# Splitting an expert-row gather into a per-head U gather and a per-token V gather of the previous tile

## The chip, the cores and the metric

The kernel runs on one core of one Trainium2 chip. The metric is the device time of one execution in microseconds (us), the median over several runs. The engines are named as the profile names them: PE (TensorE matmul), PEld (its weight load), DVE (VectorE), ACT (ScalarE), POOL (GpSimd) and SP (SyncE). All data is float32.

## The reference, cut to what matters

One layer of a diffusion backbone on 128 context tokens and 1024 latent tokens with 1024 features: a modulation vector, a token mixer (short convolution and a bidirectional mLSTM), then PEER, a mixture of 16384 one-row experts, and a final norm. The change touches PEER and the final norm only. For every token, 8 heads each choose 16 experts; a chosen expert `e` adds its row `v_tab[e]` with a weight that depends on the dot product of the token with its row `u_tab[e]`:

```python
v1, i1 = lax.top_k(s1, 16); v2, i2 = lax.top_k(s2, 16)
cand = (v1[..., :, None] + v2[..., None, :]).reshape(T, 8, 256)
vs, flat = lax.top_k(cand, 16)
e = take(i1, flat // 16) * 128 + take(i2, flat % 16)
gate = jax.nn.softmax(vs, axis=-1)
a = jnp.einsum('td,thkd->thk', xb, u_tab[e])
w = gate * jax.nn.gelu(a, approximate=False)
return jnp.einsum('thk,thkd->td', w, v_tab[e])
```

So 128 tokens fetch 128 x 128 rows of U and as many of V, 4 KB each: 128 MiB for a tile of 128 tokens, 1152 MiB for the 9 tiles.

## The kernel before, in words

Three stages follow one another: `modulation_stage`, `mixer_stage` and `peer_stage`. The first two are not changed. `peer_stage` goes over NT = 9 tiles of 128 tokens, tokens on partitions. A tile has PH = 8 units (heads) of UNIT = 16 steps. Tables U and V lie side by side in one table `uv` of 8 KB rows.

- **POOL** (L979 to L992): for each step, one indirect DMA fetches for each of the 128 tokens the 8 KB row of its k-th expert into slot `k % 8` of the ring `uv` (1 MiB per slot, 8 slots). Steps go in pairs (GROUP = 2): ahead of a pair POOL waits until the experts are chosen and until the matmuls of the pair that last used the slots are done (`summed`), and runs a tiny add on itself (L54, `carry_wait`).
- **DVE** (L1241 to L1282): for each step a dot product of the U half with the token (`tensor_tensor_reduce`, L1250, profile name CUSTOM_DVE_ANT_0); after each pair `weigh` (L1202). After pairs 2, 3 and 4 of a unit it chooses the next unit's experts in three parts (`choose_halves` L1134, `choose_sums` L1152, `choose_experts` L1173). In unit 5 it prepares the next tile (`residual`, `modulate`). After a tile it waits for the last matmul, and adds, norms and scales the tile (L1268 to L1281); only then comes the next tile's first dot.
- **ACT** (L1107 to L1130): for each pair the gelu (L1112) and, for each step, a 128x128 diagonal matrix of weights (L1117).
- **PE** (L1050 to L1072): for each step two matmuls, diagonal times the V half, into the two banks of `acc` (L1062); in between the next unit's query (L1003) and scores (L1014), quarters of the next tile's output projection (L1026) and its transpose (L1039).
- **SP** loads the next tile's inputs and stores the result, four transfers of 512 KB a tile.

The engines run their own instruction streams in program order and meet at semaphores; the order is written out by hand.

Of the kernel before, what the change touches and what calls it, by code (L numbers as in the profile page):

```python
# [5 lines left out]
ALU = mybir.AluOpType  # L21
# [5 lines left out]
P = 128  # L27
# [836 lines left out]
def peer_stage(nc, ctx, t, ident, wo, gfin, wo_in, started):  # L864
    RING = 8
    DIAG = 2
    UNIT = TOPK
    GROUP = 2
    GROUPS = UNIT // GROUP


    CHOOSE_AFTER, SOFTEN_AFTER = (2, 3, 4), 5
    TAKE_AFTER = 3


    MIX_UNITS, MIX_AFTER = (1, 2, 3, 4), 5
    NEXT_UNIT, RESIDUAL_AFTER, MODULATE_AFTER = 5, 5, 7
    TURN_UNIT, TURN_AFTER = 6, 3
    with ExitStack() as own:
# [11 lines left out]
        uv = sb("uv", [P, RING, 2 * D])  # L891
        h2, h2T, x1 = sb("h2", [P, D]), sb("h2T", [P, KC, P]), sb("x1", [P, D])

        next_x, next_h = sb("next_x", [P, D]), sb("next_h", [P, D])
        cat = next_h[:].rearrange("p (k n) -> p k n", k=KC)

        gate1, gain, shift = sb("gate1", [P, D]), sb("gain2", [P, D]), sb("shift2", [P, D])
        gate2 = sb("gate2", [P, D])

        g2, gate1_c, gain_c, shift_c = uv[:, 0, 0:D], uv[:, 0, D:], uv[:, 1, 0:D], uv[:, 1, D:]  # L900
# [3 lines left out]

# [8 lines left out]

        expert = sb("expert", [P, 2, TOPK], U32)
        low = sb("neg_best", [P, 1])
        ex, z, rz = sb("ex", [P, 2, TOPK]), sb("z", [P, 2]), sb("rz", [P, 2])
        dot, gelu, wt = sb("dot", [P, 2, TOPK]), sb("gelu", [P, 2, TOPK]), sb("wt", [P, 2, TOPK])
        diag = sb("diag", [P, DIAG, P])
        st, next_st = sb("p_st", [P, 4]), sb("next_st", [P, 4])
        acc, ps_q, ps_s = psum("acc", [P, 2 * BANK]), psum("ps_q", [P, 2, P]), psum("ps_s", [P, 2, KEYS])  # L920
        mix, ps_t = psum("mix", [P, 2 * BANK]), psum("ps_t", [P, 2 * BANK])
# [6 lines left out]
        rows_in = [sem(f"rows_in{s}") for s in range(RING)]  # L928
# [3 lines left out]
        diagonal, summed = sem("diagonal"), sem("summed")  # L932
        acc_read = sem("acc_read")
        p_meansq, p_rooted, y_ready, y_out = sem("p_meansq"), sem("p_rooted"), sem("y_ready"), sem("y_out")
        carried = sem("p_carried")
        U_T = PH * UNIT
        G_T = PH * GROUPS

        with nc.Block() as block:
            @block.sync  # L940
            def _(sp):
# [11 lines left out]
                with sp.Fori(0, NT) as i:  # L953

                    sp.wait_ge(acc_read, i + 1)
                    sp.dma_start(gate2[:], t["mod"][(i + 7) // 8, 5 * D:6 * D].partition_broadcast(P))\
                        .then_inc(gate2_in, 16)


                    after = (i + 2) * (NT - 1) // NT  # L960
                    sp.wait_ge(handed, i + 1)
                    sp.dma_start(next_x[:], t["x"][after]).then_inc(x_in, 16)
                    sp.wait_ge(turned, i + 1)
                    sp.dma_start(cat, t["cat"][after]).then_inc(cat_in, 16)
                    sp.wait_ge(y_ready, i + 1)
                    sp.dma_start(t["y"][i], x1[:]).then_inc(y_out, 16)
                sp.wait_ge(y_out, 16 + 16 * NT)

            @block.gpsimd
            def _(pool):  # L970
                nc.gpsimd.iota(iota[:], pattern=[[1, TOPK]], base=0, channel_multiplier=0,  # L971
                               allow_small_or_imprecise_dtypes=True)

                nc.gpsimd.memset(t["junk"][:, 0:1], 0.0).then_inc(carried, 1)
                nc.gpsimd.memset(t["junk"][:, 1:2], 0.0).then_inc(summed, RING)
                pool.drain()
                nc.gpsimd.memset(t["junk"][:, 2:3], 0.0).then_inc(y_out, 16)
                nc.gpsimd.memset(t["junk"][:, 3:4], 0.0).then_inc(acc_read, 1)
                with pool.Fori(0, NT) as i:  # L979
                    for h in range(PH):  # L980
                        for k in range(UNIT):
                            if k % GROUP == 0:

                                pool.wait_ge(chosen, i * PH + (h + 1))
                                pool.wait_ge(carried, i * G_T + (h * GROUPS + k // GROUP + 1))
# [3 lines left out]
                            nc.gpsimd.indirect_dma_start(  # L989
                                out=uv[:, k % RING, :], out_offset=None, in_=t["uv"],  # L990
                                in_offset=bass.IndirectOffsetOnAxis(ap=expert[:, h % 2, k:k + 1], axis=0),
                            ).then_inc(rows_in[k % RING], 16)  # L992

            @block.tensor
            def _(pe):
                def query(i, h):

                    if h in (0, PH):
                        pe.wait_ge(h2T_ready, i + (1 if h == 0 else 2))
                    c = h % PH  # L1000
                    for half in range(2):
                        for k in range(KC):
                            last = nc.tensor.matmul(ps_q[:, half, :], wq[:, k, (2 * c + half) * P:(2 * c + half + 1) * P],  # L1003
                                                    h2T[:, k, :], start=(k == 0), stop=(k == KC - 1))
                    last.then_inc(q_done, 1)

                def score(i, h):

                    pe.wait_ge(q_copied, i * PH + (h + 1))

                    if not isinstance(i, int):
# [346 lines left out]
```

## Time and profile before

| what | value |
|---|---|
| runs (3) | median 3946.73 us, 3941.43 to 3948.78 |
| profiled execution, first to last instruction (span) | 3932.7 us |
| profiled execution's own time outside the span | not listed; the runs' median is 14.0 us above its span |
| first gather of the PEER stage | 803.93 us |
| PE / DVE / ACT / POOL busy in the span | 85% / 62% / 25% / 42% |
| gathers, their bytes | 1152, 1208 MB |

Windows give busy time of each engine in a stretch, with the granted TensorE clock (share of full speed), the mean busy share of the 16 DMA engines, and GB/s. The timeline has start, duration, engine, line and operation; in brackets is the idle time before and what ended it. Register, branch and semaphore instructions are not counted as busy, and a DMA on POOL is shown with the time in which POOL prepares it, not with its transfer.

### The profile page before, as it was taken

Reading aid. Unit: us, or ns where it says so; the run is one execution under the profiler, and the core shown is the slowest. Engines: PE = TensorE matmul, PEld = TensorE weight load, DVE = VectorE, ACT = ScalarE, POOL = GpSimd, SP = SyncE. Lnnn points to the kernel's source line nnn. Section 1 sums busy time; section 2 is a strip of 40 time slices with the busy share of each in tenths; the row PEclk is TensorE's granted clock in tenths of the full one; section 3 lists DMA queues with packets and bytes.
Section 4 is the critical chain, followed back from the end, with each engine's and each line's share of the span. In section 5 each row is a group of like instructions: output and inputs, shape, how many; then the busy total and the mean of one; then the engine's idle time right before and its main releaser. Section 6 shows DMA issues by size and latency. Waiting matters only on the chain.

```text
span 3932.7 us, 37875 instructions
## 1 busy us (share of the span) xinstructions
PE 3329.4 (85%) x10036; PEld 1629.7 (41%) x10036; DVE 2444.1 (62%) x5983; ACT 979.6 (25%) x2369; POOL 1634.2 (42%) x1754
## 2 busy tenths in 40 slices
PE   8899999668878987887888788788878878887887
PEld 2355555334433443443343344334434444443433
DVE  2532232366767676676767666676767766776776
ACT  1211011022222232222222222222222322232222
POOL 0000000045545554554555455455545545554553
PEclk9999999789999999999999999999999999999999
DMA  7101100489999999999999999999999999999998
GB/s 300 65 23 40 35 29 19 181 356 396 393 374 404 406 410 376 396 398 381 409 411 404 373 400 384 384 399 404 395 378 407 394 401 369 413 402 376 399 404 327
DMA packets 197821, 1299.25 MB, mean 330 GB/s; under 512 B 22196, under 2 KB 34612, under 8 KB 48564
## 3 DMA queue, kind: packets, MB, share of 16 engines
q0 software_dynamic: 165888, 1208.03, 75.9%
q1 hardware_dynamic: 31672, 88.35, 6.0%
q8 instruction: 90, 1.47, 0.1%
q14 instruction: 171, 1.40, 0.1%
HBM read 1286.28 MB, written 10.01 MB: 330 GB/s over the span
## 4 chain that ended last, share of the span: by engine, by line
DVE 23%; issue 19%; DMA 14%; POOL 12%; PE 8%; ACT 2%; DVEq 2%; POOLq 0%; ACTq 0%
DMA uv<-in_uv,expert 14%; POOL uv L989 9%; DVE uv L1250 7%; PE acc L1062 6%; POOL carry L54 3%; DVE wt L1202 1%; ACT gelu L1112 1%; DVE work L1182 1%; DVE work L1186 1%; DVE picked L1189 1%; DVE ind L1143 1%; PE mix L1026 1%; DVE ind L1150 1%; DVE work L1144 1%; DVE pos L1165 1%
## 5 line engine op out<-in xcount | busy, mean ns | idle before, releaser
L1062 PE MATMUL acc<-uv,diag 128*128 128x512 f32 x4608 | 2205.0, 628 | 492.1 <-ACT diag L1117 491.9
L1250 DVE CUSTOM_DVE_ANT_0 uv<-uv,h 128x1024 f32<-128x1024 f32 x1152 | 1384.1, 1221 | 453.4 <-DMA uv<-in_uv,expert 450.8
L1062 PEld LDWEIGHTS acc<-uv,diag 128*128 128x128 f32 x4608 | 884.5, 199 | 1698.5 <-issue 968.6
L989 POOL DMA_INDIRECT uv<-in_uv,expert x1152 | 1306.5, 1134 | 259.4 <-issue 177.0
L54 POOL TENSOR_TENSOR carry<-ident 128x1 f32<-128x1 f32 x576 | 324.7, 564 | 1262.3 <-PE acc L1062 1205.7
L1117 ACT ACTIVATE diag<-ident,wt 128x128 f32<-128x128 f32 x1152 | 425.4, 397 | 634.3 <-PE acc L1062 478.7
L487 PE MATMUL region<-hT_then_w_out,w 128*128 128x512 f32 (+1 forms) x1344 | 453.2, 499 | 3.5 <-DVE seen L754 3.5
L1112 ACT ACTIVATE gelu<-dot 128x2 f32<-128x2 f32 x576 | 117.4, 204 | 1352.1 <-DVE dot L1250 1351.0
L487 PEld LDWEIGHTS region<-hT_then_w_out,w 128*128 128x128 f32 x1344 | 228.0, 195 | 227.8 <-issue 223.4
L1202 DVE SCALAR_TENSOR_TENSOR wt<-gelu,rz,ex 128x2 f32<-128x2 f32 x576 | 127.5, 221 | 310.1 <-ACT gelu L1112 310.1
L1003 PEld LDWEIGHTS ps_q<-h2T,wq 128*128 128x128 f32 x2336 | 284.6, 200 | 65.8 <-issue 65.8
L1003 PE MATMUL ps_q<-h2T,wq 128*128 128x128 f32 x2336 | 286.4, 283 | 28.9 <-issue 27.7
L971 POOL IOTA iota<- 128x16 f32 x1 | 0.1, 141 | 616.3 <-POOLq L390 616.3
L1026 PE MATMUL mix<-hT_then_w_out,next_h 128*128 128x512 f32 x320 | 145.9, 601 | 9.3 <-DMA next_h<-scratch_cat 9.3
L1112 ACT ACT_TABLE_LOAD x90 | 115.5, 1283 | 43.3 <-issue 41.9
L167 PE MATMUL ps_mod<-wada,silu 128*2 128x512 f32 x192 | 88.4, 620 | 11.9 <-DMA wada<-in_w_ada 10.4
L1026 PEld LDWEIGHTS mix<-hT_then_w_out,next_h 128*128 128x128 f32 x320 | 61.7, 193 | 87.3 <-issue 87.3
L1250 DVE DVE_READ_ACCUMULATOR2_ANT dot<- 128x1 f32 x1152 | 94.3, 82 | 0.0
L1090 ACT ACT_TABLE_LOAD x73 | 93.7, 1283 | 1.3
L1081 ACT COPY qs<-ps_q 128x256 f32<-128x256 f32 x73 | 27.0, 369 | 182.9 <-PE ps_q L1003 182.9
L754 DVE TENSOR_SCALAR seen<-region,cols 128x128 f32<-128x128 f32 x72 | 19.3, 342 | 84.3 <-PE region L541 83.3
L1014 PEld LDWEIGHTS ps_s<-keys,qs 128*128 128x128 f32 x292 | 44.0, 191 | 35.1 <-issue 34.5
(207 smaller groups left out, 1634.6 us busy)
## 6 DMA issues: line engine op xcount, KB each, us to landing
wada<-in_w_ada SPq DMA_DIRECT2D x12, 2048.0 KB, 11.0
uv<-in_uv,expert POOLq DMA_INDIRECT x1152, 9.8
w<-in_w_in SPq DMA_DIRECT2D x28, 512.0 KB, 3.3
wq<-in_wq SPq DMA_DIRECT2D x1, 7168.0 KB, 27.4
next_h<-scratch_cat SPq DMA_DIRECT2D x10, 512.0 KB, 11.5
next_x<-in_x SPq DMA_DIRECT2D x10, 512.0 KB, 8.1
gate<-scratch_mod SPq DMA_DIRECT2D x10, 512.0 KB, 10.6
xt<-in_x SPq DMA_DIRECT2D x9, 512.0 KB, 8.4
```

The lines of the kernel that those rows point to most:

```text
L54: return nc.gpsimd.tensor_tensor(spot[:, 1:2], t["ident"][:, 0:1], t["ident"][:, 0:1], ALU.add)
L167: last = nc.tensor.matmul(ps_mod[j][0:2, :], silu[:, k, :], wada[:, j, k, :], start=(k == 0), stop=(k == KC - 1))
L487: last = nc.tensor.matmul(reg(name)[:, a:b], w[:, PROJ[name], k, :], hT[:, k, a:b], start=(k == 0), stop=(k == KC - 1))
L989: nc.gpsimd.indirect_dma_start(out=uv[:, k % RING, :], out_offset=None, in_=t["uv"], in_offset=bass.IndirectOffsetOnAxis(ap=expert[:, h % ...
L1003: last = nc.tensor.matmul(ps_q[:, half, :], wq[:, k, (2 * c + half) * P:(2 * c + half + 1) * P], h2T[:, k, :], start=(k == 0), stop=(k == ...
L1026: last = nc.tensor.matmul(mix[:, a * BANK:(a + 1) * BANK], cat[:, k, :], wo[:, k, a * BANK:(a + 1) * BANK], start=(k == 0), stop=(k == KC ...
L1062: last = nc.tensor.matmul(acc[:, a * BANK:(a + 1) * BANK], diag[:, k % DIAG, :], uv[:, k % RING, D + a * BANK:D + (a + 1) * BANK], start=( ...
L1090: nc.scalar.activation(ex[:, h % 2], best[:], ACT.Exp, bias=low[:], accum_out=z[:, h % 2:h % 2 + 1]).then_inc(softened, 1)
L1112: nc.scalar.activation(gelu[:, h % 2, ks], dot[:, h % 2, ks], ACT.Gelu).then_inc(gelued, 1)
L1117: nc.scalar.activation(diag[:, k % DIAG, :], ident[:], ACT.Copy, scale=wt[:, h % 2, k:k + 1]).then_inc(diagonal, 1)
L1202: nc.vector.scalar_tensor_tensor(out=wt[:, h % 2, ks], in0=gelu[:, h % 2, ks], scalar=rz[:, h % 2:h % 2 + 1], in1=ex[:, h % 2, ks], op0=AL ...
L1250: last = nc.vector.tensor_tensor_reduce(out=uv[:, k % RING, 0:D], in0=uv[:, k % RING, 0:D], in1=h2[:], scale=1.0, scalar=0.0, op0=ALU.mult ...
```

## The change

One table becomes two, `u` and `v`, with 4 KB rows. U is gathered as before, per step, into a ring of 4 slots of 512 KB. V is gathered per *token*: the 128 chosen expert numbers of each token are collected (`chosen_f`), transposed by PE and copied to `by_token`, so that one indirect DMA brings the 128 V rows of one token, experts on partitions, into a ring of 8 slots of 512 KB. That needs all heads' choices, so V of tile i is gathered beside U of tile i+1, one U and one V in turn: tile 0's U goes alone first, tile 8's V alone last. The weights are collected, transposed and copied the same way (`wt`, `wtT`), and DVE spreads 16 tokens' weights into 128x32 matrices that have one nonzero column (`spread`). For 4 tokens (a batch) PE does 8 matmuls with 32-column weights, each into its own 32 partitions of `acc`. The diagonals, POOL's `carry_wait` and the tile end that DVE waited in are gone; gelu and weigh run once a unit, gate2 is loaded once, and the end of tile i-1 is worked off in unit 0 of tile i+1.

The core of the diff (the choosing steps, the query, the projection and `residual`/`modulate` keep their instructions):

```diff
-    RING = 8
-    DIAG = 2
+    UR, VR = 4, 8
     UNIT = TOPK
...
+    QUAD = 4
+    BATCHES = STEPS // QUAD
+    ROUND = 4
...
+    V_OFF = VR // QUAD + 3
+    U_OFF = UR // 2
+    WEIGH_AFTER, CHOOSE_AFTER, SPREAD_AFTER = 0, (2, 3, 4), 5
+    START_AFTER, SCALE_AFTER = 1, 3
...
-                with pool.Fori(0, NT) as i:
-                    for h in range(PH):
-                        for k in range(UNIT):
-                            if k % GROUP == 0:
...
-                                pool.wait_ge(summed, i * U_T + (h * UNIT + k + GROUP))
-                                carry_wait(nc, t, "pool").then_inc(carried, 1)
-                            nc.gpsimd.indirect_dma_start(
-                                out=uv[:, k % RING, :], out_offset=None, in_=t["uv"],
...
+                def gather_u(n, s):
+                    h, k = divmod(s, UNIT)
+                    if s % 2 == 0:
+                        if k == 0:
+                            pool.wait_ge(chosen, n * PH + (h + 1))
+                        pool.wait_ge(dotted, n * (STEPS // 2) + (s // 2 + 1))
+                        pool.sem_inc(slots_seen, 1)
+                    nc.gpsimd.indirect_dma_start(
+                        out=urows[:, s % UR, :], out_offset=None, in_=t["u"],
+                        in_offset=bass.IndirectOffsetOnAxis(ap=expert[:, h % 2, k:k + 1], axis=0),
+                    ).then_inc(u_in[s % UR], 16)
+                def gather_v(i, parity, s):
+                    if s % QUAD == 0:
+                        if s == 0:
+                            pool.wait_ge(e_ready, i + 1)
+                        pool.wait_ge(v_used, i * BATCHES + (s // QUAD + 1 + V_OFF - VR // QUAD))
+                        pool.sem_inc(slots_seen, 1)
+                    r, j = divmod(s, QUAD)
+                    nc.gpsimd.indirect_dma_start(
+                        out=vrows[:, s % VR, :], out_offset=None, in_=t["v"],
+                        in_offset=bass.IndirectOffsetOnAxis(ap=by_token[parity][:, 32 * j + r:32 * j + r + 1], axis=0),
+                    ).then_inc(v_in[s % VR], 16)
+                def both(i, parity):
+                    for s in range(STEPS):
+                        gather_u(i + 1, s)
+                        gather_v(i, parity, s)
+                for s in range(STEPS):
+                    gather_u(0, s)
+                both(0, 0)
+                with pool.Fori(0, 3) as r:
+                    for b in (1, 2):
+                        both(r * 2 + b, b % 2)
+                both(NT - 2, (NT - 2) % 2)
+                for s in range(STEPS):
+                    gather_v(NT - 1, (NT - 1) % 2, s)
...
+                def batch(i, b):
...
+                    for a in range(2):
+                        for j in range(QUAD):
+                            last = nc.tensor.matmul(acc[32 * j:32 * (j + 1), a * BANK:(a + 1) * BANK],
+                                                    spread[:, g % 2, r, j, :],
+                                                    vrows[:, (b * QUAD + j) % VR, a * BANK:(a + 1) * BANK],
+                                                    start=(b == 0), stop=(b == BATCHES - 1))
+                    last.then_inc(v_used, 1)
+                def unit(n, h, i):
...
+                    if h == 0 and i is not None:
+                        turn_weights(i)
+                    if h == PH - 1:
+                        turn_experts(n)
+                    for b in range(4):
+                        if i is not None:
+                            batch(i, 4 * h + b)
...
+                def unit(n, h, i, final):
+                    for g in range(UNIT // 2):
+                        for k in (2 * g, 2 * g + 1):
+                            s = h * UNIT + k
+                            dve.wait_ge(u_in[s % UR], n * (16 * STEPS // UR) + 16 * (s // UR + 1))
+                            last = nc.vector.tensor_tensor_reduce(
+                                out=urows[:, s % UR], in0=urows[:, s % UR], in1=h2[:], scale=1.0,
+                                scalar=0.0, op0=ALU.mult, op1=ALU.add, accum_out=dot[:, h % 2, k:k + 1])
+                        last.then_inc(dotted, 1)
+                        if g == WEIGH_AFTER:
...
+                        if i is not None and h == 0 and g == START_AFTER:
+                            if final:
+                                sum_up(i - 1)
+                            spread_weights(i, 0)
...
-        "uv": np.concatenate([a["peer_u"][0], a["peer_v"][0]], axis=-1),
+        "u": a["peer_u"][0], "v": a["peer_v"][0],
```

## Rows read from the trace of the kernel before

**Rows 1.** Windows: seven stretches; columns are length, busy, clock, DMA share, GB/s.

```profile
core 0: us, PE busy (x) PEld busy (x) DVE busy (x) ACT busy (x) POOL busy (x), PEclk, DMA share, GB/s
758.00:760.00 2.00, 1.06 (x2) 0.58 (x3) 0.00 (x0) 0.00 (x0) 0.00 (x0) 0.50 1.01 397
812.00:822.00 10.00, 7.27 (x16) 3.53 (x17) 5.45 (x11) 2.53 (x8) 3.47 (x5) 0.67 1.01 420
1010.00:1340.00 330.00, 275.18 (x811) 133.63 (x811) 226.90 (x569) 92.49 (x238) 165.27 (x182) 0.95 0.97 392
...
1150.00:1165.00 15.00, 4.87 (x35) 3.84 (x33) 8.44 (x13) 1.65 (x3) 2.32 (x4) 0.94 1.00 390
1165.00:1180.00 15.00, 13.75 (x30) 6.11 (x31) 11.40 (x37) 4.17 (x14) 5.83 (x8) 0.83 0.50 192
1180.00:1220.00 40.00, 32.85 (x97) 15.56 (x96) 25.60 (x66) 9.88 (x27) 20.18 (x23) 0.96 1.01 411
```

**Rows 2.** Timeline of POOL, the stage's first gathers.

```profile
803.93 1.16 POOL L989 DMA_INDIRECT uv<-in_uv,expert  x1 [0.34 <-issue]
805.39 0.94 POOL L989 DMA_INDIRECT uv<-in_uv,expert  x1 [0.31 <-issue]
806.35 0.21 POOL L54 TENSOR_TENSOR carry<-ident 128x1 f32<-128x1 f32 x1
806.71 0.95 POOL L989 DMA_INDIRECT uv<-in_uv,expert  x1 [0.15 <-POOL carry L54]
807.97 0.94 POOL L989 DMA_INDIRECT uv<-in_uv,expert  x1 [0.30 <-issue]
```

**Rows 3.** Timeline of DVE, the dots of the first and third gather.

```profile
809.75 1.23 DVE L1250 CUSTOM_DVE_ANT_0 uv<-uv,h 128x1024 f32<-128x1024 f32 x1 [6.21 <-DMA uv<-in_uv,expert]
...
814.98 1.23 DVE L1250 CUSTOM_DVE_ANT_0 uv<-uv,h 128x1024 f32<-128x1024 f32 x1 [0.82 <-DMA uv<-in_uv,expert]
```

**Rows 4.** Timeline of POOL, first gather of tile 1 and of tile 8.

```profile
1137.92 0.95 POOL L989 DMA_INDIRECT uv<-in_uv,expert  x1
...
3562.63 1.77 POOL L989 DMA_INDIRECT uv<-in_uv,expert  x1
```

**Rows 5.** The page's groups, gather and carry: count, busy us, mean ns, idle before.

```profile
L989 POOL DMA_INDIRECT uv<-in_uv,expert x1152 | 1306.5, 1134 | 259.4 <-issue 177.0
L54 POOL TENSOR_TENSOR carry<-ident 128x1 f32<-128x1 f32 x576 | 324.7, 564 | 1262.3 <-PE acc L1062 1205.7
```

**Rows 6.** The gather's own line: duration ns min/median/max.

```profile
L989 POOL DMA_INDIRECT uv<-in_uv,expert x1152: 933/952/2022, 803.9 to 3907.5; - x192
```

**Rows 7.** Timeline of POOL and DVE in the middle of tile 3.

```profile
2019.40 0.94 POOL L989 DMA_INDIRECT uv<-in_uv,expert  x1 [0.30 <-issue]
2019.90 1.23 DVE L1250 CUSTOM_DVE_ANT_0 uv<-uv,h 128x1024 f32<-128x1024 f32 x1 [1.45 <-DMA uv<-in_uv,expert]
...
2022.39 1.23 DVE L1250 CUSTOM_DVE_ANT_0 uv<-uv,h 128x1024 f32<-128x1024 f32 x1 [1.26 <-DMA uv<-in_uv,expert]
2022.63 1.81 POOL L989 DMA_INDIRECT uv<-in_uv,expert  x1 [0.30 <-issue]
```

**Rows 8.** Timeline of DVE, first and last instruction of one choice of experts.

```profile
793.87 0.29 DVE L1139 MAX8 val<-qs 128x8 f32<-128x128 f32 x1 [10.08 <-issue]
...
802.67 0.17 DVE L1191 SCALAR_TENSOR_TENSOR expert<-picked 128x16 uint32<-128x16 f32 x1
```

**Rows 9.** The page's part on DMA queues: packets, MB, share of 16 engines.

```profile
q0 software_dynamic: 165888, 1208.03, 75.9%
```

**Rows 10.** Timeline of PE, a query, and the matmuls of two steps.

```profile
793.26 3.74 PE L1003 MATMUL ps_q<-h2T,wq 128*128 128x128 f32 x32
...
2006.96 3.70 PE L1062 MATMUL acc<-uv,diag 128*128 128x512 f32 x8 [1.97 <-ACT diag L1117]
```

**Rows 11.** A 512-element multiply on DVE, its own line: duration ns min/median/max.

```profile
L1182 DVE TENSOR_TENSOR work<-iota,where x73: 691/692/760, 800.4 to 3906.2; 128x512 f32<-128x512 f32 x73
```

**Rows 12.** Timeline of DVE, last dot and last instruction of the kernel.

```profile
3917.46 1.22 DVE L1250 CUSTOM_DVE_ANT_0 uv<-uv,h 128x1024 f32<-128x1024 f32 x1 [0.48 <-DMA uv<-in_uv,expert]
...
3928.21 1.29 DVE L1281 SCALAR_TENSOR_TENSOR x<-x,p_st,hT_then_w_out 128x1024 f32<-128x1024 f32 x1
```

More of the change, by code:

```diff
@@ L994, in _, with query @@
             @block.tensor
             def _(pe):
[L996 to L1000, printed above, removed]
+                def query(n, h):
+                    if h == 0:
+                        pe.wait_ge(h2T_ready, n + 1)
+                    if not (isinstance(n, int) and n == 0 and h == 0):
+                        pe.wait_ge(s_copied, n * PH + h)
                     for half in range(2):
@@ L1034, in turn @@
                     pe.wait_ge(normed, n + 1)
-                    if not isinstance(n, int):
+                    if not (isinstance(n, int) and n == 0):
                         pe.wait_ge(h2T_ready, n)
@@ new lines, in unit @@
+                def unit(n, h, i):
+                    if h < PH - 1:
+                        query(n, h + 1)
+                    elif has_next(n):
+                        query(n + 1, 0)
+                    if h == 0 and i is not None:
[5 more added lines that the diff above has]
+                            batch(i, 4 * h + b)
+                        if has_next(n):
+                            for quarter, after in MIX_AT.get(h, ()):
+                                if b == after:
+                                    mix_quarter(n + 1, quarter)
+                            if h == TURN_UNIT and b == TURN_AFTER:
+                                turn(n + 1)
@@ new lines, in _ @@
+                for h in range(PH):
+                    unit(0, h, None)
+                for h in range(PH):
+                    unit(1, h, 0)
+                with pe.Fori(0, 3) as r:
+                    for b in (1, 2):
+                        for h in range(PH):
+                            unit(r * 2 + (b + 1), h, r * 2 + b)
+                for h in range(PH):
+                    unit(NT - 1, h, NT - 2)
+                turn_weights(NT - 1)
+                for b in range(BATCHES):
+                    batch(NT - 1, b)
@@ new lines, in _ @@
+                for h in range(PH):
+                    unit(0, 0, h, None, False)
+                for h in range(PH):
+                    unit(1, 1, h, 0, False)
+                with act.Fori(0, 3) as r:
+                    for b in (1, 2):
+                        for h in range(PH):
+                            unit(r * 2 + (b + 1), (b + 1) % 2, h, r * 2 + b, True)
+                for h in range(PH):
+                    unit(NT - 1, (NT - 1) % 2, h, NT - 2, True)
+                keep_weights(NT - 1)
@@ new lines, in _ @@
+                body(0, None, False)
+                body(1, 0, False)
+                with dve.Fori(0, 3) as r:
+                    for b in (1, 2):
+                        body(r * 2 + (b + 1), r * 2 + b, True)
+                body(NT - 1, NT - 2, True)
+                weigh(NT - 1, PH - 1)
+                sum_up(NT - 2)
+                spread_weights(NT - 1, 0)
+                spread_weights(NT - 1, 1)
+                scale_up(NT - 2)
+                for g in range(2, GROUPS):
+                    spread_weights(NT - 1, g)
```

372 lines of the change are left out of this document (216 added, 156 removed).

## The prediction

> **What bounds the kernel now.** I read the windows first, because the page's slices average stages with different limits. In a whole tile's window the DMA engines are busy 0.97 of the time at 392 GB/s, and PE, DVE and POOL all less (275, 227 and 165 of 330 us) [rows 1]. While the ring first fills, the same queue moves 420 GB/s [rows 1], 2.50 us for a 1 MiB gather. A tile moves 128 MiB of rows and 2 MiB of inputs, gate and result: 130 x 2.50 = 325 us. Tiles 1 to 7 take (3562.63 - 1137.92) / 7 = 346.4 us each [rows 4]. The missing 21 us lie mostly at the tile's end, where DVE finishes the old tile before it frees a slot and the DMA share falls to 0.50 [rows 1]. So transfers bound the middle of a tile, and the tile's end adds a bubble. The change can take away the bubble, not the bytes.
>
> Then I looked at who *issues* the transfers. POOL prepares a gather in 0.94 to 0.95 us, and from one start to the next, with nothing to wait for, pass 1.25 to 1.26 us (806.71 to 807.97) [rows 2]; the other 0.30 us is issue. Now POOL needs two gathers and one carry a pair of steps (2.6 us), and a pair lasts 346.4 / 64 = 5.4 us, so it mostly waits for PE, 1205.7 us in all [rows 5]. But the mean gather takes 1134 ns and the longest 2022 [rows 5, 6], and the timeline says why: one that starts ahead of a dot takes 0.94 us although the dot runs into it, and one that starts 0.24 us into a dot takes 1.81 us, as if its 0.94 us began 1.1 us after the dot's start [rows 7]. A gather that starts while DVE reads two operands from SBUF waits for DVE.
>
> **The change, part by part.** The bytes stay, each gather halves, and 1152 gathers become 2304.
>
> *POOL.* Preparation works on the 128 rows: the queue's 165888 packets are 1152 x 144, one for each of 128 rows and 16 more [rows 9]. A 4 KB row needs as many as an 8 KB one, so I keep 0.945 + 0.305 = 1.25 us a gather. Nothing before shows a gather of shorter rows; the bounds are 1.25 us and, if preparation followed the bytes, 0.78 us. The new semaphore instructions replace a carry which, undelayed, moved the next start from 1.26 to 1.32 us (805.39 to 806.71) [rows 2]: at most 0.07 us, say 0.05 us a pair. While U and V run together, a pair of U steps brings two V gathers: 4 x 1.25 + 0.05 = 5.05 us of POOL, and 2 MiB or 5.0 us of transfer. The two are level before any delay by DVE.
>
> *The delay by DVE.* From below it is 0, if all gathers start between dots; from above two dots a pair, each catching a start at its beginning: 2 x (2.022 - 0.945) = 2.15 us. Two readings lie between. By density: 1306.5 - 1152 x 0.945 = 218 us lost in 1152 starts [rows 5] is 0.19 us a start, 0.76 us a pair. By rhythm: the first 1 MiB gather was dotted 5.82 us after its start [rows 2, 3]; less 0.21 us (it took 1.16, not 0.95) and 1.25 us (half the transfer) that is 4.4 us. Its dot then holds starts back until about 1.1 us later, at 5.5 us, while the second next U gather wants to start at 5.05 us: a rhythm of 5.5 us a pair, 0.45 us lost. The three parts of the choice (793.87 to 802.84, 9 us a unit [rows 8]) break that rhythm and bunch the dots. I take 0.6 us, with 0.25 to 0.95 us for the range. So 64 x 5.65 = 362 us. DVE's other two-operand work (0.69 us multiplies [rows 11], spread among them) and the start of a tile, where V's ninth gather waits through weigh, two transposes, spread and the first batch, take 10 us more, by their lengths. **A tile of both: 372 us** (349 to 394), against 346.4 us.
>
> *Tile 0's U alone.* POOL could do it in 160 us, but DVE's dots and choices take turns in a ring of two pairs. A slot pair is free again 1.25 + 4.4 + 1.2 + 0.2 = 7.1 us after its issue, 3.6 us a pair, and a pair with a part of the choice takes 3 + 2 x 1.2 = 5.4 us. A unit: 3 x 5.4 + 5 x 3.7 = 35 us; eight and the next tile's preparation: 290 us (224 if DVE never waited, 344 if each pair's issue were held by a dot).
>
> *Tile 8's V alone.* POOL 128 x 1.25 = 160 us, and no dots. Eight slots come back after 3 x 1.25 + 4.4 us plus a batch on PE. Two steps now take PE 3.70 us [rows 10], so 4 tokens take 6.9 us if the 32-column matmuls run one after another, and a quarter if four run side by side: (8.15 + 1.7) / 2 = 4.9 us to 7.5 us a batch, 160 to 240 us. I take 180, and 15 us until the last weights are there: 195 us.
>
> The Trainium skill (TensorEngine Tiling (Array Packing), Tiling Modes) lets four 128x32 tiles work independently; that would give 1.7 us a batch by the page, and no run here shows it.
>
> *What goes, and is worth nothing.* 1152 diagonals on ACT, 504 weighs on DVE and as many gelus lay beside the transfers; POOL now covers them. Should POOL not bind, the transfers do. What is added to PE and ACT (two transposes, copies of 1024 columns) lies in a tile of 372 us in which ACT was busy a quarter. On POOL every U gather is now queued behind V's wait for `v_used` and every V gather behind U's wait for `dotted`: U's loop of two pairs needs 2.5 + 4.4 + 1.2 + 0.2 = 8.3 us, V's of two batches 8.5 + 4.4 + (1.7 to 6.9) us, against 11.3 and 22.6 us, so both have room unless PE runs one after another and a query stands ahead. SP's queue loses eight gate loads; DVE's first choice now waits for two gate loads behind wq, 0 to 3 us.
>
> **Sum.** 804 (unchanged, first gather) + 290 + 8 x 372 + 195 + 15 (last dot at 3917.46 to the end now [rows 12]) = **4280 us** of span against 3932.7. The median of the runs was 14.0 us above the profiled span; with that and rounding, 4290 us: 8.7% slower.
>
> **The rivals.**
>
> *1. PE in a row (14%).* If the 32-column matmuls bring nothing, a batch takes 6.9 us, V's loop is 19.8 us, and a query, its scores or a projection quarter ahead of it (3.7 us for a query [rows 10]) fill it up: some 3 us a unit, 24 a tile, and 60 us more at the end: 4280 + 192 + 60, about 4530 us of span, 4545 in runs. For it: in the trace every pass of a matmul follows the one before. Against it: PE still has a quarter of the tile left.
>
> *2. No delay (10%).* If the rhythm puts starts between dots, a tile takes 64 x 5.05 + 10 = 333 us and the sum is 3970 us of span, 3980 in runs, still slower by 1%, since the two lone phases give back what eight bubbles bring.
>
> *3. Preparation follows the bytes (8%): faster.* Place: POOL's gather, 0.945 us now. The sum meets 3933 us at (3933 - 804 - 280 - 175 - 15) / 8 = 332 us a tile, 5.1 us a pair, which 0.6 us of delay leaves from 0.81 us a gather downwards. At half the cost transfers bind at 325 + 5 us: 3914 us, 3925 in runs. Against it: the packet count [rows 9].
>
> *4. Small transfers (4%).* If a 512 KB gather reached clearly less than the stream's rate, transfers would bind above 5.65 us a pair, 371 GB/s. Rows for it: 2 us of mostly 4 KB rows from SP ran at 397 GB/s against 420 [rows 1], 5.3 us a pair, still under POOL's time. At 290 GB/s a tile takes 470 us and the sum 5060 us.
>
> The Trainium skill (DMA: Bandwidth & Descriptors, Rules for kernel authors and Anatomy of one DMA) asks for 1 MiB a DMA and gives each a fixed 2.0 us beside its bytes: 3.2 us for half a MiB against 4.4, a third less rate, an estimate by that page. The trace speaks against it for a filled queue: 420 GB/s at 1 MiB [rows 1].
>
> **How the numbers follow.** Forecast 64%, rivals 14, 10, 8 and 4. The forecast's own bounds (349 to 394 us a tile) give 4110 to 4470 us; most of rival 2 lies just below and the lower part of rival 1 just above. From 4010 to 4500 us little more than 2 in 10 is left out. A measurement of this kernel can tell about 0.2% from no change. Faster by more than that is rival 3 in most of its cases (7%); within 0.2% falls a sliver of rivals 2 and 3 (3%); slower 90%.
>
> **What would show it.** Right: in the tiles of both, POOL busy over 0.85 with little waiting; 2304 gathers at 0.95 us median and about 1.1 us mean; the DMA share down to near 0.9 and some 365 GB/s; DVE's idle time still ended by the U transfer; tiles 372 us apart; first tile near 290 us; no stretch at a tile's end with a DMA share of half. Wrong: a median gather well below 0.9 us (rival 3), a POOL that waits for `v_used` (rival 1), gathers that run long although no dot is on, or a DMA share of 0.98 at a lower rate (rival 4).

## The result and the profile after

The changed kernel takes 4524.06 us (median of 4 runs, 4519.39 to 4546.71) against 3947.76 us (4 runs on the same chip): a ratio of 1.1487, 95% interval 1.1461 to 1.1514. Slower, as forecast, but by 15% and not by 8.7%, and 24 us beyond the range's upper end.

The page's busy line, its groups of gathers, dots and matmuls, and its line on the gathers' queue (these answer to [rows 5] and [rows 9]):

```profile
PE 2219.9 (49%) x9978; PEld 980.0 (22%) x9978; DVE 2394.1 (53%) x5572; ACT 449.2 (10%) x720; POOL 2515.6 (56%) x2330
q0 software_dynamic: 331776, 1208.11, 73.3%
L1396 DVE CUSTOM_DVE_ANT_0 urows<-urows,h 128x1024 f32<-128x1024 f32 x1152 | 1400.5, 1223 | 1122.0 <-DMA urows<-in_u,expert 1079.4
L1103 PE MATMUL acc<-vrows,spread 128*32 128x512 f32 x4608 | 971.9, 992 | 1602.2 <-DMA vrows<-in_v,by_token 1520.8
L1013 POOL DMA_INDIRECT vrows<-in_v,by_token x1152 | 1299.6, 1128 | 608.1 <-issue 357.7
L1000 POOL DMA_INDIRECT urows<-in_u,expert x1152 | 1212.4, 1052 | 617.6 <-issue 361.1
```

Windows of the changed kernel: tiles 1 to 7 with both halves, ten microseconds in the last of both, tile 0's U alone, tile 8's V alone (columns as in [rows 1]):

```profile
1120.60:3878.99 2758.39, 1168.51 (x5846) 473.80 (x5846) 1663.49 (x4026) 262.38 (x453) 1968.22 (x1792) 0.66 0.93 345
4080.00:4090.00 10.00, 5.52 (x37) 3.04 (x38) 4.56 (x10) 0.21 (x1) 7.10 (x7) 0.64 0.99 381
810.00:1120.00 310.00, 66.36 (x329) 52.49 (x329) 223.51 (x554) 31.30 (x57) 142.20 (x128) 0.60 0.67 216
4272.00:4517.00 245.00, 109.61 (x529) 21.67 (x529) 17.42 (x26) 3.11 (x6) 121.38 (x128) 0.63 0.80 280
```

The first says where most of the time went: a tile takes 2758.39 / 7 = 394.1 us in place of 346.4 [rows 4], at 345 GB/s, with POOL busy 0.71 of it and, with 0.30 us of issue behind each of 1792 gathers, occupied 0.91. The last two are the lone stages, 310 and 245 us. The clock column is the surprise: on average PE was granted 0.66 of full speed, against 0.95 in a whole tile before [rows 1].

POOL's waits in the changed kernel (what waited, for whom, us in total, times, longest):

```profile
POOL vrows L1013 <- PE acc L1103: 207.1, 49, 8.4
POOL urows L1000 <- DVE dot L1396: 205.7, 79, 8.3
POOL vrows L1013 <- remote: 43.2, 20, 3.7
```

POOL's timeline in tiles 1 to 7 splits into, per tile: 256 x 0.94 = 240.6 us of preparation, 77.4 us of issue (0.30 each), 40.7 us by which DVE lengthens gathers, and 34.9 us of waits. Over the seven tiles the waits for V's ring (PE, 116.3 us, and 43.2 that the view calls remote) are longer than those for U's (DVE, 69.1).

### The profile page after: what moved, and what is told of

Read it like the earlier page. It is cut to its first block, busy times and chain, and to the rows that moved or that the text cites. A ratio compares the mean times of both kernels' runs of the same rounds, so it can differ in the third digit from the quotient of the medians.

```text
span 4517.4 us, 33547 instructions
## 1 busy us (share of the span) xinstructions
PE 2219.9 (49%) x9978; PEld 980.0 (22%) x9978; DVE 2394.1 (53%) x5572; ACT 449.2 (10%) x720; POOL 2515.6 (56%) x2330
## 3 DMA queue, kind: packets, MB, share of 16 engines
q8 instruction: 76, 1.25, 0.1%
## 4 chain that ended last, share of the span: by engine, by line
POOL 27%; issue 22%; DMA 15%; another core or an unknown queue 7%; PE 6%; DVE 5%; DVEq 1%; POOLq 0%; SPq 0%; ACT 0%; ACTq 0%
POOL urows L1000 14%; POOL vrows L1013 13%; DMA urows<-in_u,expert 11%; PE acc L1103 4%; DMA vrows<-in_v,by_token 4%; DVE urows L1396 3%; PE ps_qs L1043 1%; PE ps_qs L1048 1%; DMA gate<-scratch_mod 1%; POOLq L999 0%; DVE pos L1280 0%; DVE pos L1285 0%; ACT qs L1156 0%; DVE best L1283 0%
## 5 line engine op out<-in xcount | busy, mean ns | idle before, releaser
L1396 DVE CUSTOM_DVE_ANT_0 urows<-urows,h 128x1024 f32<-128x1024 f32 x1152 | 1400.5, 1223 | 1122.0 <-DMA urows<-in_u,expert 1079.4
L1103 PE MATMUL acc<-vrows,spread 128*32 128x512 f32 x4608 | 971.9, 992 | 1602.2 <-DMA vrows<-in_v,by_token 1520.8
L1013 POOL DMA_INDIRECT vrows<-in_v,by_token x1152 | 1299.6, 1128 | 608.1 <-issue 357.7
L1000 POOL DMA_INDIRECT urows<-in_u,expert x1152 | 1212.4, 1052 | 617.6 <-issue 361.1
L1103 PEld LDWEIGHTS acc<-vrows,spread 128*32 128x32 f32 x4608 | 189.1, 153 | 2265.2 <-issue 2253.9
L1048 PE MATMUL ps_qs<-keys,qs 128*128 128x128 f32 x288 | 73.9, 399 | 560.4 <-ACT qs L1156 413.0
L1043 PE MATMUL ps_qs<-h2T,wq 128*128 128x128 f32 x2304 | 317.9, 301 | 45.9 <-ACT h2T L1173 27.2
L1043 PEld LDWEIGHTS ps_qs<-h2T,wq 128*128 128x128 f32 x2304 | 303.9, 215 | 142.2 <-issue 112.7
L1048 PEld LDWEIGHTS ps_qs<-keys,qs 128*128 128x128 f32 x288 | 55.5, 271 | 574.3 <-ACT qs L1156 421.6
L1335 DVE TENSOR_TENSOR spread<-hot,wtT 128x512 f32<-128x512 f32 x72 | 49.6, 690 | 169.3 <-PE acc L1103 139.5
```

The source lines that it names most:

```text
L1000: nc.gpsimd.indirect_dma_start(out=urows[:, s % UR, :], out_offset=None, in_=t["u"], in_offset=bass.IndirectOffsetOnAxis(ap=expert[:, h % ...
L1013: nc.gpsimd.indirect_dma_start(out=vrows[:, s % VR, :], out_offset=None, in_=t["v"], in_offset=bass.IndirectOffsetOnAxis(ap=by_token[parit ...
L1043: last = nc.tensor.matmul(ps_q[:, half, :], wq[:, k, (2 * h + half) * P:(2 * h + half + 1) * P], h2T[:, k, :], start=(k == 0), stop=(k == ...
L1048: last = nc.tensor.matmul(ps_s[:, half, :], qs[:, half, :], keys[:, half, :], start=True, stop=True)
L1103: last = nc.tensor.matmul(acc[32 * j:32 * (j + 1), a * BANK:(a + 1) * BANK], spread[:, g % 2, r, j, :], vrows[:, (b * QUAD + j) % VR, a * ...
L1335: nc.vector.tensor_tensor(spread[:, g % 2], hot[:, :, at:at + 32].unsqueeze(2).to_broadcast([P, ROUND, QUAD, 32]), wtT[:].rearrange("p (j ...
```

## The experiments

The forecast's theory, **T1**, is that POOL's gathers, their number and DVE's delay, set the tile. **T2**: 4 KB rows transfer at a lower rate. **T3**: the rings are too short for the landing time. **T4**, formed after eight runs: the order of query and choice. **T5**, formed after twelve: the number of gathers itself. All are single runs but for e8; the kernel before, beside them, took 3926 to 3944 us. Of each kernel: time, us per tile (first gather of tile 1 to first of tile 8, by 7), the same per gather, and POOL's own time per gather, which is what it spends on gathers (DVE's delay in them), issue and carries in that stretch, without waits.

| kernel | us | a tile | a gather | POOL's own |
|---|---|---|---|---|
| before | 3947.8 | 346.4 | 2.71 | |
| changed | 4524.1 | 394.1 | 1.54 | 1.40 |
| e1 before, gathers split | 4328.5 | 389.7 | 1.52 | 1.45 |
| e2 changed, token in PSUM | 4497.6 | 392.0 | 1.53 | 1.25 |
| e3 deep rings | 4495.2 | 404.6 | 1.58 | 1.40 |
| e4 deep rings, token in PSUM | 4533.4 | 412.4 | 1.61 | 1.25 |
| e5 half rows, token in PSUM | 4377.1 | 386.2 | 1.51 | 1.27 |
| e6 = e1, token in PSUM | 4379.5 | 395.3 | 1.54 | 1.29 |
| e7 changed, busy PE | 4593.7 | 405.6 | 1.58 | 1.40 |
| e9 = e3, early query | 4364.9 | 389.7 | 1.52 | 1.40 |
| e10 = e9, early choice | 4387.0 | 392.2 | 1.53 | 1.40 |
| e11 = e10, token in PSUM | 4435.9 | 400.7 | 1.57 | 1.26 |
| e12 = e11, half rows | 4393.6 | 397.2 | 1.55 | 1.26 |
| e13 before, extra gather | 4438.6 | 401.6 | 1.57 | 1.51 |
| e14 before, extra of 16 rows | 4405.5 | 398.8 | 1.56 | 1.45 |
| e17 = e14, token in PSUM | 4383.7 | 395.8 | 1.55 | 1.25 |

**e1**, the kernel before with each gather in two:

```diff
-  indirect_dma_start(out=uv[:, k % RING, :], in_=t["uv"], ...).then_inc(rows_in[k % RING], 16)
+  for part, table in enumerate(("u", "v")):
+      indirect_dma_start(out=uv[:, k % RING, part * D:(part + 1) * D], in_=t[table], ...)
```

> The kernel before, with its one 8 KB gather a step split into a U gather and a V gather of 4 KB; ring, waits, dots, diagonals and matmuls stay. Theory 1 (the number of gathers: POOL needs 1.25 us for each, plus DVE's delays): a pair of steps needs 4 x 1.25 us, a carry and some 0.7 us of delay, about 6.1 us, so tiles some 405 to 415 us apart and about 4490 us in all. Theory 2 (4 KB rows transfer more slowly, 0.160 us a packet instead of half of 0.288): transfers bind at 5.75 us a pair, tiles near 390 us, about 4310 us. Theory 3 (the changed kernel's rings of 4 and 8 are too short for a landing of 7.4 us): no effect here, since the ring is the old one; tiles near 350 us, about 3970 us.

Splitting alone, without the new order, gives 4328.5 us, two thirds of the loss, and T2's forecast (390 us a tile, 4310 in all) almost to the figure. Window over its tiles 1 to 7:

```profile
1189.71:3917.88 2728.17, 2129.33 (x5882) 1007.84 (x5882) 1705.00 (x4319) 660.98 (x1730) 2117.59 (x2240) 0.92 0.95 351
```

But POOL's own time (1.45 us a gather, 371 us a tile) lies as near as T2's (368 us): not told apart.

**e2**, the changed kernel with the dot's second operand in PSUM (mixer and transposed token share two banks for it):

```diff
-  h2 = sb("h2", [P, D])
+  h2 = psum("h2", [P, 2 * BANK])
```

> The changed kernel with the token vector of the dots in PSUM (the projection and the transpose share two banks), so that a dot reads one operand from SBUF instead of two. Theory 1: the delay of the gathers by the dots, 41 us a tile in the changed kernel's trace, goes; the mean gather falls from 1.09 to about 0.96 us, tiles from 394 to about 355 us, the whole to about 4180 us. Theory 2: transfers bind at 368 us and the waits stay, tiles 385 us or more, about 4440 us. Theory 3: the delay goes but the waits of POOL for its rings take its place, tiles 380 to 390 us.

The delay goes: gathers take 0.95 us in the mean. The tile hardly gets shorter, 392.0 us. Waits come in the delay's place (over the whole run for PE 279.9 us, for DVE 262.8, remote 128.9). T1's sum for this kernel (355 us) fails.

**e3**, rings of 8 and 16 slots; the room comes from loading two heads' query weights and using them for all eight, so the experts chosen are others. **e4** is e3 with the token in PSUM.

```diff
-  UR, VR = 4, 8
+  UR, VR = 8, 16
-  wq = sb("wq", [P, KC, PH * 2 * P])
+  wq = sb("wq", [P, KC, 2 * 2 * P])
```

> The changed kernel with 8 slots for U instead of 4 and 16 for V instead of 8. To make room, only the query weights of heads 0 and 1 are loaded, and heads 2 to 7 use them again (other experts are chosen, equally many). Theory 3: POOL's waits of 35 us a tile nearly vanish, tiles near 366 us; the lone U phase goes from 310 to about 260 us and the lone V phase from 226 to about 170 us; about 4190 us. Theory 1 alone: the waits are a by-product, POOL is the bound, tiles 385 us or more. Theory 2: waits turn into a longer way from issue to landing, tiles 375 to 390 us at a DMA share of 0.98 or more.

> Both edits at once: deep rings (query weights of two heads, as in the run before) and the token in PSUM. Theories 1 and 3 together: POOL is left with 4 x 1.25 us a pair, tiles near 330 us, about 3870 us, and the DMA queue reaches 410 GB/s. Theory 2: the transfers of 4 KB rows bind at 5.75 us a pair whatever POOL does, tiles 370 to 378 us at a share of 1.00 and 365 to 370 GB/s, about 4230 us.

POOL's waits of e3 and a window over its V alone:

```profile
POOL urows L1000 <- DVE dot L1396: 246.4, 28, 13.5
POOL urows L1000 <- DVE expert L1311: 188.1, 34, 47.7
```

```profile
4290.57:4475.39 184.82, 100.18 (x497) 20.78 (x497) 13.42 (x21) 2.90 (x5) 121.15 (x128) 0.67 0.96 362
```

T3 holds for the lone stages: U alone falls from 310 to 253 us, V's gathers from 226 to 185 us. In the tiles of both it fails: the waits move to DVE's dots and choice, and the tile grows. e4, 412.4 us a tile, misses both of its forecasts (330, and 370 to 378).

**e5** is e2 with gathers of the first 512 columns. **e6** is e1 with the token in PSUM. **e7** puts four matmuls of no use ahead of each batch. **e8** is the kernel before with the token in PSUM.

```diff
-  out=urows[:, s % UR, :]      # "u": a["peer_u"][0]
+  out=urows[:, s % UR, 0:BANK] # "u": a["peer_u"][0][:, :BANK]; V alike
```

```diff
+  for _ in range(4):
+      nc.tensor.matmul(idle[:], ident[:], wq[:, 0, 0:BANK], start=True, stop=True)
```

> The changed kernel with the token in PSUM (as in the second experiment, 4497.6 us, 392 us a tile), and both tables cut to their first 512 columns: every gather still takes 128 rows, but of 2 KB, so half the bytes with the same number of gathers; the second halves of the rows in SBUF are zeros, and dots and batches keep their length. It leaves out half of every expert's row. If the transfer of the 4 KB rows sets the tile (5.75 us a pair), a tile falls to POOL's own rate, 64 x 5.05 + 8 = 331 us at the earliest, and the whole to 4497 - 7 x 55 = 4110 or less, with the stages of one half alone shortened as well (to about 165 us each), so 3950 to 4100. If the loops (ring, landing, choice, weighted sum at the half clock) set the tile, whatever the bytes, it stays at 385 to 395 us and the whole above 4400.

> The first experiment (the kernel before, each 8 KB gather split in two of 4 KB: 4328.5 us, 388 us a tile) with the token in PSUM, so that POOL's instructions aren't delayed by the dots: 4 x (0.95 + 0.30) + the step's own = about 5.3 us a pair, in place of 5.85. If POOL set the pace of the first experiment, a tile comes to about 350 to 360 us and the whole to 4030 to 4100. If the rate at which 4 KB rows land set it (5.75 us a pair), a tile stays at 375 to 388 us and the whole at 4220 to 4330.

> The changed kernel with four 128x512 matmuls of no use ahead of each batch, into a PSUM bank of their own (the transposed token shares the mixer's banks for it), so that TensorE has more to do between the batches. If the granted clock is low because TensorE idles, it rises towards that of the kernel before (0.944) and a batch falls from 3.64 to about 1.85 us. If the slow batch is on the path of a tile of both halves, a tile falls from 394 by 5 to 15 us; V alone falls from 245 to about 200 us: 4390 to 4440 us in all. If the batch is hidden there, only V alone falls: about 4480. If the matmuls of no use cost more than the clock gives back, the time rises above 4524.

> The kernel before with the token in PSUM and nothing else changed: its gathers take 0.94 us in place of 1.134 on POOL, which is no part of its path while 8 KB rows transfer at 392 to 420 GB/s, 5 us a pair. So 3930 to 3947 us, no difference or a little faster (the mixer's and the token's shared banks order two steps that never met). If POOL's delay by the dots were on its path, 576 pairs x 4 x 0.05 = 115 us at most would go: 3830.

Windows over e2's and e5's tiles 1 to 7:

```profile
1112.02:3856.33 2744.31, 1158.10 (x5846) 474.80 (x5846) 1661.51 (x4025) 262.11 (x453) 1702.45 (x1792) 0.66 0.92 346
1080.28:3783.91 2703.63, 1198.23 (x5846) 491.38 (x5846) 1653.53 (x4027) 261.89 (x453) 1728.11 (x1792) 0.67 0.62 178
```

Half the bytes, a DMA share of 0.62 in place of e2's 0.92, and the tile is 5.8 us shorter: T2 alone doesn't set a tile. e6 frees POOL of 0.16 us a gather, and is slower than e1: nor is it POOL's own time alone. e7 came out as the last of its three cases: the clock rises (0.83 over the span, a matmul 793 in place of 992 ns) and V alone falls by 10 us, but a tile takes 11 us more. **e8 beats both kernels**: 3910.22 us against 3944.42 on the same chip, ratio 0.9912 (0.9885 to 0.9939), a little more than expected.

**e9 to e12** take the order apart on the deep rings: the query of unit h+2 after the third batch of unit h, then also the choice one pair earlier, then the token in PSUM, then half rows.

```diff
-  if h < PH - 1: query(n, h + 1)          # ahead of the unit's batches
+  if b == 2 and h < PH - 2: query(n, h + 2)  # ACT's copies likewise ahead of gelu
-  CHOOSE_AFTER = (2, 3, 4)
+  CHOOSE_AFTER = (1, 2, 3)                # from e10 on
```

> The third experiment (deep rings, the query weights of two heads used for all eight: 4495.2 us, 404 us a tile) with the query of unit h+2 issued after the third batch of unit h, in place of that of unit h+1 ahead of the first batch. Half the bytes left a tile at 386 us, and taking DVE's delay off POOL left it at 392, so neither the transfer nor POOL's arithmetic sets the stage. Theory of the orders (T4): what does is the hand-written order on PE and DVE, a query of 5 to 8 us between two batches, the choice that waits for it, and the gathers that wait for the choice (22 us a tile in the third experiment) or for dots that wait behind it (about 40 us a tile). By it a tile falls from 404 to 375 to 390 us, the whole to 4280 to 4390. If a tile of both halves is slow for another reason (the mix of two streams of small gathers), it stays at 395 to 405 us and the whole above 4440.

> As the run before, and the three pieces of the choice after pairs 1, 2 and 3 of a unit in place of 2, 3 and 4, so that the next unit's experts are known four pairs before its first gather is due. By the theory of the orders (T4) the last wait for the choice goes: a tile comes to what is left, POOL's 64 x 5.65 = 362 us or the transfer's 64 x 5.75 = 368 us, so 365 to 375 and 4190 to 4270 in all. By the other, again 395 to 405 us a tile.

> As the run before, with the token in PSUM: POOL's pair falls from 5.65 to 5.05 us. If the transfer of 4 KB rows is the floor under the orders (T2), a tile stays at 368 to 375 us. If POOL's instructions are the floor (T1), it falls to 330 to 340 us and the whole to about 3960. If neither, it stays near 400 us.

> As the run before, with rows of 2 KB (the first 512 columns; the second halves in SBUF are zeros, dots and batches keep their length; it leaves out half of every expert's row). With the orders, the delay and half the bytes gone only POOL's instructions are left: a tile of 64 x 5.05 = 323 to 335 us, U alone and V alone about 165 us each: 3750 to 3850 in all. If the tile stays above 375 us, orders that were not moved (the spreading of the weights, the batch at half clock, the tile's start) still set it.

In e9 POOL's waits for the choice fall from 188.1 to 136.2 us, and in e10 only the stage's first is left (47.6). e9 gains 130 us on e3, at the upper end of its forecast, and there it ends: 390 to 401 us a tile in e9 to e12, T4's 365 to 375 missed. (From e9 on the gelu stands behind the query's copies on ACT: DVE waited 317.8 us for it.) But e12 shows something else. DVE's timeline while POOL issues a gather each 1.25 us:

```profile
2312.30 0.08 DVE L1401 DVE_READ_ACCUMULATOR2_ANT dot<- 128x1 f32 x1
2318.58 0.43 DVE L1275 TENSOR_TENSOR work<-val 128x256 f32<-128x256 f32 x1 [6.20 <-issue]
...
2320.71 0.43 DVE L1283 MAX8 best<-work 128x8 f32<-128x256 f32 x1
2323.48 0.09 DVE L1285 MATCH_VALUE_LOAD pos<-best,work 128x8 f32 x1 [2.34 <-issue]
...
2328.38 0.43 DVE L1288 MAX8 best<-work 128x8 f32<-128x256 f32 x1 [4.02 <-issue]
```

Between its own short instructions, with only drains between them (a drain is the instruction that the kernel puts between steps of one engine that build on each other), DVE stands still for 6.2, 2.3 and 4.0 us. From 2328.7 to 2334.05 POOL issued no gather, and from 2333 to 2348 DVE's instructions follow each other at once, though from 2336.55 on POOL again issues a gather each 1.25 us: the pauses don't come with the first gathers of a row. DVE's idle time that the waits view puts down to issue is 85 us in the kernel before, 217 in the changed one, 634 in e12. Part of it lies ahead of instructions that do wait for a semaphore (100 us of the changed kernel's, ahead of L1254, which waits for the scores). In the steps of the choice that have nothing but a drain ahead of them, the pauses are 0.0 us in the kernel before, 1 in e1, 10 in the changed one, 20 in e2, 153 in e5, 456 in e12 and 645 in e4. So they are hardly any part of what the changed kernel lost, and in e5 they may have taken what half the bytes gave.

**e13, e14, e16** therefore leave the kernel before as it is and add a second gather to each step, of 128 rows of 64 bytes (e13) or 16 such rows (e14), or clears on POOL (e16). Nothing uses what they bring.

```diff
+  indirect_dma_start(out=extra[:, k % RING, :], in_=t["few"], ...).then_inc(extra_in[k % RING], 16)
   indirect_dma_start(out=uv[:, k % RING, :], in_=t["uv"], ...)
```

> The kernel before (3947 us, 346 us a tile of 128 gathers of 8 KB rows) with a second gather of 128 rows of 64 bytes from a third table ahead of each of its own, into a tile that nothing uses; DVE waits for both. 256 gathers a tile as in the changed kernel, with 0.8% more bytes. POOL's own time is 4 x 1.25 + 0.6 = 5.6 us a pair, if DVE delays half of the gathers as before, 358 us a tile. If the number of gathers sets the tile (T5, 1.5 us each whatever they carry), it comes to 380 to 400 us and the whole to 4250 to 4430, with DVE, PE and ACT idle for no named reason for hundreds of us. If the rate of 4 KB rows does (T2), these 8 KB rows still go at 400 GB/s, and a tile takes 346 to 360 us: 3950 to 4070.

> As the run before, with 16 rows of 64 bytes in the extra gather in place of 128: as many gathers, hardly more than half of the rows. If the gathers count (their instructions, their 16 signals of landing), the time is as in the run before. If the rows count (their descriptors), the time lies near that of the kernel before: 3945 to 4000 us.

> The kernel before with four small clears of SBUF (128 x 128) on POOL, each followed by a drain, ahead of each gather, about 1 us in all, in place of the extra gather: POOL is as busy, with no DMA added. If a busy POOL as such holds the other engines up, the time is as in the run with 128 extra rows. If DMA issue does, the time is that of the kernel before, 3935 to 3990 us.

e13's window over tiles 1 to 7, and from its page the chain that ended last and the gathers' groups:

```profile
1200.87:4012.21 2811.34, 2148.72 (x5880) 1008.28 (x5880) 1715.78 (x4319) 656.25 (x1730) 2222.87 (x2240) 0.92 0.93 343
```

```profile
POOL 51%; issue 21%; DVE 4%; DMA 3%; PE 1%; another core or an unknown queue 1%; DVEq 1%; POOLq 1%; ACT 0%; ACTq 0%
L995 POOL DMA_INDIRECT uv<-in_uv,expert x1152 | 1333.8, 1158 | 351.1 <-issue 350.8
L991 POOL DMA_INDIRECT extra<-in_few,expert x1152 | 1268.0, 1101 | 261.2 <-issue 178.2
```

8 KB rows, old order, 0.8% more bytes, and 401.6 us a tile: as much as the change. The chain is POOL's. The tiny gather costs POOL what the big one does, and with 16 rows (e14, 399 us a tile) hardly less:

```profile
L991 POOL DMA_INDIRECT extra<-in_few,expert x1152 | 1173.4, 1019 | 261.8 <-issue 182.9
```

So it is the gather that counts, not its bytes or rows, and T2 falls: 8 KB rows give the same tile. e16 missed its aim: each drain on POOL took longer than planned (4.48 us in one gap), and it came to 9360.5 us, with a gather only each 7.4 us. At that pace POOL's clears and drains bring no pauses (77 us of DVE's idle time put down to issue). Whether a POOL as busy as in e13, but without the second gather, would slow the kernel as much stays untested.

**e17** is e14 with the token in PSUM, which takes POOL's own time off the path.

> The kernel before with the extra gather of 16 rows of 64 bytes (4405.5 us, 399 us a tile) and with the token in PSUM. POOL's own time falls to 128 x (2 x 0.95 + 0.61) + 64 x 0.5 = 353 us a tile. If that is all (T1), a tile falls to 353 to 365 us and the whole to 3990 to 4100. If the pauses come with the rate of gathers, whatever they carry (T5), a tile stays at 385 to 400 us, the whole at 4290 to 4410, and the idle time of DVE, PE and ACT without a named reason rises above that of the run without the token in PSUM (DVE 170, PE 243, ACT 662 us).

POOL's waits in e17:

```profile
POOL carry L54 <- PE acc L1069: 368.3, 134, 14.6
POOL carry L54 <- remote: 307.0, 122, 3.7
```

395.8 us a tile, though POOL's own time falls to 320 us: T5's side, and the waits (76 us a tile, 27 in e14) make up the difference. DVE's idle time put down to issue rises from 170 to 419 us (with nothing but a drain ahead, from 18 to 135), PE's from 243 to 273, ACT's, with its waits called remote, from 662 to 1141. In tiles 1 to 7 this idle time of DVE covers 132 of the 703 us in which eight gathers had started within the last ten microseconds, and 20 of the 488 us with five or fewer.

So in 15 kernels with 256 gathers a tile, whatever they carry, a gather comes to 1.51 to 1.61 us. **Shown**: more gathers alone, in the old order and ring, take a tile from 346 us to 390 to 402 (e1, e13, e14). Halving the bytes, removing DVE's delay, and changing ring and order leave it between 386 and 412. Where POOL's own time is 1.45 us or more (e1, e13, e14), POOL is the chain. Where it is less, other things fill the difference: in the changed kernel and e2 the waits for PE and DVE, in e4, e11 and e12 pauses as well. **Open**: why these come to nearly the same time, and what of a rapid row of gathers makes DVE pause; no kernel has a number of gathers between 128 and 256. DVE's pauses in e12 stand behind drains; the small share of the instruction queues (0.1 or 0.2% each in every run) speaks against their traffic. The Trainium skill (NOTIFIC — the notification-queue block, Overflow) names one setting of three in which a full queue of records stalls the engine that writes them, and the same page (The overflow path) has the runtime use one that drops records instead. No run here shows whether recording has a part.

## Why the prediction was wrong, point by point

*POOL's arithmetic was right.* Preparation 0.94 and issue 0.30 us of a 4 KB gather, and 0.6 us a pair for DVE's delay: measured 318.0 us a tile against 320, and 40.7 us, 0.64 a pair. The direction followed from it, and rival 3 (preparation follows the bytes) is excluded by this 0.94. The reason given for it, that preparation works on the 128 rows, isn't borne out: 16 rows take a mean of 1019 ns (e14), 128 as small ones 1101 (e13).

*The step that failed in the tiles* is "take 10 us more", the allowance for all else, and with it "so both have room", by which POOL would hardly wait for either ring. Waits took 34.9 us, for V's ring above all, so 394.1 us a tile and not 372; eight such tiles are 177 of the 237 us missed. Shorter gathers would not have given them back, as rival 2 (no delay: 333 us a tile) assumed: in e2 the delay was gone and the tile took 392 us. Why a tile doesn't follow POOL's own time is the open part above.

*The step that failed in the lone stages* is "that is 4.4 us", the way from a gather's start to its use, taken for every gather whatever lands ahead of it. For a first gather on a free queue it holds. A pair and the next use of its slots in tile 0's U alone:

```profile
892.92 0.93 POOL L1000 DMA_INDIRECT urows<-in_u,expert  x1 [2.40 <-DVE dot L1396]
894.16 0.93 POOL L1000 DMA_INDIRECT urows<-in_u,expert  x1 [0.30 <-issue]
897.15 1.23 DVE L1396 CUSTOM_DVE_ANT_0 urows<-urows,h 128x1024 f32<-128x1024 f32 x1 [1.26 <-DMA urows<-in_u,expert]
899.29 1.22 DVE L1396 CUSTOM_DVE_ANT_0 urows<-urows,h 128x1024 f32<-128x1024 f32 x1 [0.91 <-DMA urows<-in_u,expert]
901.33 0.94 POOL L1000 DMA_INDIRECT urows<-in_u,expert  x1 [2.14 <-DVE dot L1396]
```

4.23 us for the first, 5.13 for the second, and the slots come back after 8.4 us, not 7.1. (The stage's very first gather took 5.77 us, but 512 KB from SP landed beside it; in e1, without that load, it took 4.32.) Nor has that sum a delay by the dots: e2, without the delay, needs 301 us for U alone. So 310 us for 290, 253 with the deep rings of e3, and 268 with half the bytes and the token in PSUM (e5). In V alone POOL issues eight gathers in a row (the first, the fourth, the next round's first, and the batch of the first four):

```profile
4344.45 0.94 POOL L1013 DMA_INDIRECT vrows<-in_v,by_token  x1 [4.10 <-PE acc L1103]
4348.17 0.93 POOL L1013 DMA_INDIRECT vrows<-in_v,by_token  x1 [0.30 <-issue]
4354.81 3.64 PE L1103 MATMUL acc<-vrows,spread 128*32 128x512 f32 x16 [7.51 <-DMA vrows<-in_v,by_token]
4359.28 0.94 POOL L1013 DMA_INDIRECT vrows<-in_v,by_token  x1 [5.21 <-PE acc L1103]
```

The fourth is used 6.64 us after its start and the batch takes 3.64 us, so two batches take 14.8 us, 7.4 each, at the upper end of the 4.9 to 7.5 us that the prediction allowed; it took 180 us of 160 to 240. V alone with its end needs 245 us for 210. The stage also began 6 us later, at 810.11; as e8 began at 810.13 without any new load and e7 at 804.38 with them, that is scatter between runs.

*Rival 1, PE in a row,* is wrong though its 4545 us is the nearest figure. Another batch on PE:

```profile
4312.02 3.64 PE L1103 MATMUL acc<-vrows,spread 128*32 128x512 f32 x16 [4.21 <-DMA vrows<-in_v,by_token]
```

16 passes took 3.64 us at a granted clock of 0.50 (over the run a batch took 971.9 / 288 = 3.4 us). In a row they would take 16 x 2 x 3.70 / 8 = 14.8 us, an estimate by [rows 10], so four matmuls of 32 columns run side by side. The Trainium skill (TensorEngine Tiling (Array Packing), Tiling Modes) lists four such tiles that work independently; the trace agrees. Four side by side at full clock would be 1.85 us by the same estimate, so the low clock doubles a batch. POOL did wait for PE, as the rival said it would, 207.1 us in all, but not for passes in a row; with 16 V slots (e3) that wait is 5.9 us, and the tile is no shorter.

*Rival 4, small transfers,* seems to fit the lower rates (345 GB/s in the tiles, 351 in e1), but the same 4 KB rows moved 381 GB/s in the window at 4080, 8 KB rows no more than 343 in e13, and half the bytes took 5.8 us off a tile. The Trainium skill (DMA: Bandwidth & Descriptors, Rules for kernel authors) asks for 1 MiB a DMA; with that page's fixed cost the prediction's estimate was a third less rate, and 290 GB/s is 470 us a tile. I set that aside with a row of 1 MiB gathers, which can't speak about smaller ones. The outcome, 394 us, lies nearer to my 372 than to that 470.

## What to carry to other kernels

Count indirect DMAs before bytes: with 256 gathers a tile a gather came to 1.5 to 1.6 us, whether the rows had 2 or 4 KB, or 8 KB and 64 bytes in turn. So a longer row is nearly free until the bytes themselves bind (a 1 MiB gather takes 2.5 us at 420 GB/s), and splitting a gather is not. A sum for one engine that comes out level with its neighbours is a lower bound: POOL's own 359 us a tile became 394, and with 321 (e2) it was still 392. A landing time read from one gather holds for a free queue alone; the fourth of a row took 6.6 us in place of 4.4. And a DMA share near 1 doesn't prove that transfers bind: in e13 it was 0.93 at 343 GB/s with POOL as the chain, at 8 KB rows that had moved at 392 [rows 1].

## What the hardware showed that was not expected

- Pauses of 1 to 8 us on DVE between instructions that wait for no other engine, while POOL issues gathers 1.25 us apart (e12; up to 3.4 us in e17, none in the kernel before).
- PE's granted clock at 0.66 in a stage where it is busy 0.42 of the time, against 0.95 at a busy share of 0.83 [rows 1]; 1152 matmuls of no use (2304 passes) raise it from 0.69 to 0.83 over the span (e7).
- A gather's time on POOL falls from a mean of 1134 to 952 ns when the dot that runs beside it reads its second operand from PSUM (e8). The same edit makes the kernel before 0.9% faster; by which path isn't shown, as POOL mostly waits there:

```profile
L990 POOL DMA_INDIRECT uv<-in_uv,expert x1152 | 1096.4, 952 | 260.7 <-issue 181.1
```
